# Two passages of a two-block transformer kernel take each chunk through two weight pieces, and sums of squares move from GpSimd to VectorE

## The diff under test

In the two passages each of the eight squares gets a buffer of its own (SQ2, or the free PR2 and PT2), and VectorE adds the eight to two behind the last chunk, in two wide adds; TensorE sums the columns of those two. GpSimd's adds are gone. TensorE takes chunk n through the first weight piece and chunk n-3 through the second. For the norms behind products the last square is no longer added on VectorE but goes to TensorE as it is; Sqrt's table is loaded by a dummy activation ahead of time; the first chunk, or all chunks, read the spread factor from PSUM in place of its copy RR. The order of chunks changes, and the staging of a piece moves before the passage (its VectorE half between the reciprocal and the spread). The staging of the glu projection's third piece moves ahead of the first glu gate. At the end VectorE makes five of the eight outputs and GpSimd three, from inputs that ScalarE has weighed and a second spread of the factor in bank 6. Two semaphores in the second attention are replaced by VectorE's own counter (not shown).

```diff
+            SQ2 = sb("SQ2", [P, DC, S], F32, x)
...
-        def spread_rms(pe, k):
+        def spread_rms(pe, k, bank=7):
 
             pe.wait_ge(rc_ready, k + 1)
             for t in range(T):
-                last = nc.tensor.matmul(ps[:, 7, t * P:(t + 1) * P], RC[:, t:t + 1].to_broadcast([P, P]), ident[:, :],
+                last = nc.tensor.matmul(ps[:, bank, t * P:(t + 1) * P], RC[:, t:t + 1].to_broadcast([P, P]), ident[:, :],
                                         start=True, stop=True)
             last.then_inc(rows_ps, 1)
...
-        ORDER[1], ORDER[2] = (2, 3, 0, 1, 4, 5, 6, 7), (5, 6, 3, 4, 0, 1, 2, 7)
+        ORDER[1], ORDER[2] = (0, 2, 3, 5, 6, 1, 4, 7), (0, 5, 6, 3, 4, 1, 2, 7)
 
         WO_BANK = (4, 5, 2, 3, 6, 1, 0, 4)
 
-        TOTAL = {2: CG[:, 0, :], 5: PR2[:, 0, 0, :]}
-
-        def pool_gather(pool, k):
-
-            total = TOTAL[k]
-            for m in range(1, DC):
-                pool.wait_ge(sq_ready, 8 * k + m + 1)
-                pool.wait_ge(sq_used, 8 * k + m - 1)
-                nc.gpsimd.tensor_tensor(total, total, SQ[:, m % 2, :], ALU.add).then_inc(sq_used, 1)
+        def own_square(k, n):
+
+            if k == 2:
+                return SQ2[:, n:n + 1, :]
+            return PR2[:, n // 2, n % 2:n % 2 + 1, :] if n < 4 else PT2[:, n // 2 - 2, n % 2:n % 2 + 1, :]
+
+        def add_squares(dve, k):
+
+            a, b = ((SQ2[:, 0:4, :], SQ2[:, 4:8, :]) if k == 2 else
+                    (PT2[:, :, :, :], PR2[:, 0:2, :, :]))
+            dve.wait_ge(sq_ready, 8 * k + 8)
+            nc.vector.tensor_tensor(a, a, b, ALU.add).then_inc(sq_used, 1)
+            a, b = ((SQ2[:, 0:2, :], SQ2[:, 2:4, :]) if k == 2 else
+                    (PT2[:, 0, :, :], PT2[:, 1, :, :]))
+            dve.wait_ge(sq_used, 8 * k + 1)
+            nc.vector.tensor_tensor(a, a, b, ALU.add).then_inc(sq_used, 5)
+
+        def two_squares(pe, k):
+
+            pe.wait_ge(sq_used, 8 * k + 6)
+            for n in range(2):
+                sq = SQ2[:, n, :] if k == 2 else PT2[:, 0, n, :]
+                column_sums(sq, n == 0, n == 1).then_inc(sq_used, 1)
 
         def add_gathered(pe, k, total=None):
 
-            pe.wait_ge(sq_used, 8 * k + 7)
-            column_sums(TMP[:, 1, :] if total is None else total, True, True).then_inc(sq_used, 1)
+            total = TMP[:, 1, :] if total is None else total
+            if k == 0:
+                pe.wait_ge(sq_used, 7)
+                column_sums(total, True, True).then_inc(sq_used, 1)
+                return
+            pe.wait_ge(sq_used, 8 * k + 6)
+            column_sums(total, True, False).then_inc(sq_used, 1)
+            pe.wait_ge(sq_ready, 8 * k + 8)
+            column_sums(SQ[:, 1, :], False, True).then_inc(sq_used, 1)
...
                 scaled_hi(act, j, m, name)
-                square_in(act, k, n, n % 2, hT[:, m:m + 1, :], total=TOTAL[k].unsqueeze(1))
+                nc.scalar.activation(own_square(k, n), hT[:, m:m + 1, :], ACT.Square).then_inc(sq_ready, 1)
 
         def normed_input_dve(dve, j, name, post):
 
...
             act.wait_ge(ms_ready, k + 1)
             nc.scalar.activation(RC[:, :], RC[:, :], ACT.Sqrt).then_inc(rt_ready, 1)
 
-        def rms_rest(dve, k, eps=EPS):
+        IN_PSUM = (1, 3, 4, 7)
+
+        RR_COPY = {0: 1, 1: 2, 2: 3, 3: 4, 5: 5, 6: 6}
+
+        def rms_rest(dve, k, eps=EPS, between=None):
             dve.wait_ge(sq_used, 8 * k + 8)
             nc.vector.tensor_scalar(RC[:, :], ps[:, 7, 0:T], 1.0 / D, eps, ALU.mult, ALU.add).then_inc(ms_ready, 1)
             dve.wait_ge(rt_ready, k + 1)
             nc.vector.reciprocal(RC[:, :], RC[:, :]).then_inc(rc_ready, 1)
+            if between:
+                between()
             dve.wait_ge(rows_ps, k + 1)
-            nc.vector.tensor_copy(RR[:, :], ps[:, 7, :]).then_inc(rr_ready, 1)
-            dve.wait_ge(rr_ready, k + 1)
+            if k not in IN_PSUM:
+                nc.vector.tensor_copy(RR[:, :], ps[:, 7, :]).then_inc(rr_ready, 1)
+                dve.wait_ge(rr_ready, RR_COPY[k])
 
         def y_bank(m):
 
...
 
         def post_chunk(dve, j, n, m, name, y):
 
-            nc.vector.scalar_tensor_tensor(TMP[:, n % 2, :], y, col(name, m), RR[:, :], ALU.mult,
+            nc.vector.scalar_tensor_tensor(TMP[:, n % 2, :], y, col(name, m), RR[:, :] if n and j < 2 else ps[:, 7, :], ALU.mult,
                                            ALU.mult).then_inc(post_tmp, 1)
+            if n == 0 and j < 2:
+                nc.vector.tensor_copy(RR[:, :], ps[:, 7, :]).then_inc(rr_ready, 1)
+                dve.wait_ge(rr_ready, RR_COPY[2 * j + 1])
             dve.wait_ge(post_tmp, 8 * j + n + 1)
             nc.vector.tensor_tensor(hT[:, m, :], hT[:, m, :], TMP[:, n % 2, :], ALU.add).then_inc(h_ready, 1)
...
+            if new in (1, 3):
+                two_pieces(pe, ph, new, norm)
+                return pairs(pe, ph, body, 1)
...
+        LAG = 3
+
+        def two_pieces(pe, ph, new, norm):
+
+            weights_ready(pe, ph, 0, 0)
+            bank_ready(pe, ph, 1)
+            for n in range(DC + LAG):
+                if n < DC:
+                    k = ORDER[new][n]
+                    pe.wait_ge(in_lo, 8 * new + n + 1)
+                    for s in range(2):
+                        ins = product(ps[:, ring(ph, s), :], 0, 8 * s + k, 1, AH[:, k:k + 1, :], AL[:, k:k + 1, :],
+                                      start=n == 0, stop=n == DC - 1)
+                        if n == DC - 1:
+                            ins.then_inc(seg_done, 1)
+                if n == LAG:
+                    weights_ready(pe, ph, 0, 1)
+                    bank_ready(pe, ph, 3)
+                    if ph == "up":
+                        pe.wait_ge(h_ready, 5)
+                if n >= LAG:
+                    k = ORDER[new][n - LAG]
+                    for s in range(2):
+                        ins = product(ps[:, ring(ph, 2 + s), :], 1, 8 * s + k, 1, AH[:, k:k + 1, :], AL[:, k:k + 1, :],
+                                      start=n == LAG, stop=n == DC + LAG - 1)
+                        if n == DC + LAG - 1:
+                            ins.then_inc(seg_done, 1)
+                if n == DC - 1:
+                    two_squares(pe, norm)
+                if n == DC + 1:
+                    spread_rms(pe, norm)
...
+        def root_table():
+
+            nc.scalar.activation(col("lneps"), col("eps"), ACT.Sqrt)
+
         def wo_act(act):
+            root_table()
...
-                    if m:
+                    if 0 < m < DC - 1:
                         gather(dve, 1, m, m % 2)
...
                 if last:
                     rms_root(act, 3)
                 stage_hi(act, "down", m, 1, last)
+            root_table()
             down_chunks(act, chunk)
 
         def down_dve(dve):
                     nc.vector.tensor_copy(YX[:, :].unsqueeze(1), bank).then_inc(y0_saved, 1)
                 if not last:
                     stage_lo(dve, "down", m, 1, last)
-                if not isinstance(m, int) or m:
+                if not last and (not isinstance(m, int) or m):
                     gather(dve, 3, m, par)
...
-                    pe.wait_ge(h_ready, 8 + 2)
+                    pe.wait_ge(h_ready, 8 + 3)
...
                 nc.scalar.activation(GP[:, b, :], ps[:, ring("ple", 2 * b + 1), :], ACT.Tanh, scale=0.5).then_inc(e_gate, 1)
+                if m == DC - 1:
+                    root_table()
                 if m < DC - 1:
                     stage_hi(act, "ple", i, b, m >= 6)
...
-                if m:
+                if 0 < m < DC - 1:
                     gather(dve, 4, m, b)
...
                 nc.scalar.activation(SQ[:, b, :], SQ[:, b, :], ACT.Tanh, scale=0.5).then_inc(glu_gate, 1)
-                stage_hi(act, "glu", i, b, i == 1)
+                if c:
+                    stage_hi(act, "glu", i, b, i == 1)
                 products(5)
...
-                stage_lo(dve, "glu", i, b, i == 1)
                 if c:
+                    stage_lo(dve, "glu", i, b, i == 1)
...
+        OUT_DVE, OUT_POOL = (0, 1, 3, 5, 7), (2, 4, 6)
+        OUT_TMP = (CG[:, 0, :], CG[:, 1, :], CV[:, 0, :])
+
         def out_dve(dve):
-            for m in range(DC):
-                nc.vector.scalar_tensor_tensor(hT[:, m, :], hT[:, m, :], col("final", m), RR[:, :], ALU.mult,
+            for m in OUT_DVE:
+                nc.vector.scalar_tensor_tensor(hT[:, m, :], hT[:, m, :], col("final", m), ps[:, 7, :], ALU.mult,
                                                ALU.mult).then_inc(out_ready, 1)
+
+        def out_act(act):
+
+            for n, m in enumerate(OUT_POOL):
+                nc.scalar.mul(OUT_TMP[n], hT[:, m, :], col("final", m)).then_inc(out_weighed, 1)
+            act.wait_ge(rows_ps, 9)
+            nc.scalar.activation(RR[:, :], ps[:, 6, :], ACT.Copy).then_inc(out_weighed, 1)
+
+        def out_pool(pool):
+            pool.wait_ge(out_weighed, len(OUT_POOL) + 1)
+            for n, m in enumerate(OUT_POOL):
```

(50 more changed lines are left out.)

## The program it belongs to

```python
def rmsnorm(x, w):                        # mean of squares over the 1024 features of a token
    return x * rsqrt(mean(x * x, -1) + 1e-6) * w

# first block
mixed = (g_a * (ya @ w_a2d) + g_b * (yb @ w_b2d)) @ w_o
h = h + rmsnorm(mixed, norm_mix_post)                   # norm 1
f = rmsnorm(h, norm_ffn_pre) @ w_up                     # norm 2
f = causal_dwconv(f, conv_ffn) + conv_ffn_b
f_gate, f_val = split(f, 2)
f = (gelu(f_gate) * f_val) @ w_down
h = h + rmsnorm(f, norm_ffn_post)                       # norm 3
e = (p @ w_ple) * sigmoid(h @ w_ple_gate)
h = h + rmsnorm(e, norm_ple_post)                       # norm 4

# second block
u = rms_norm(h, mix_norm_g_2)                           # norm 5
q, k, v, glu_a, glu_g = split(u @ w_in_2)
mixed = concat(moba_attention(q, k, v), conformer_conv(glu_a, glu_g))
h = h + mixed @ w_out_2
u = rms_norm(h, ffn_norm_g_2)                           # norm 6
h = h + (silu(u @ w_gate_2) * (u @ w_up_2)) @ w_down_2
return rms_norm(h, final_norm_g_2)                      # norm 7
```

## Baseline

| quantity | value |
|---|---|
| time, median of three runs (lowest to highest) | 1684.36 us (1683.1 to 1684.42) |
| the profiled execution: time, span | 1682.95 us, 1681.2 us |
| TensorE busy | 1565.5 us (93%) |
| VectorE busy | 898.1 us (53%) |
| ScalarE busy | 643.2 us (38%) |
| GpSimd busy | 246.3 us (15%) |
| mean granted TensorE clock, share of full speed | 0.962 |

### Its profile

How to read it: one execution, slowest core, us unless ns; L and a number is a source line. 1 busy time by engine, 2 the same in 40 slices (tenths; PEclk the granted TensorE clock), 3 DMA queues, 4 the chain that set the end, 5 groups by cost and what they waited for, 6 DMA issues and landing times. The chain is left out here.

```text
span 1681.2 us, 20702 instructions
## 1 busy us (share of the span) xinstructions
PE 1565.5 (93%) x7886; PEld 1279.8 (76%) x7886; DVE 898.1 (53%) x1291; ACT 643.2 (38%) x919; POOL 246.3 (15%) x204
## 2 busy tenths in 40 slices
PE   7996998999999979999999979789879999999997
PEld 5786996966888858888888857577548888888885
DVE  5745245576444358777742264777765544444323
ACT  5442522255223334444432233355454443343221
POOL 0003400087000020000000000368730000000000
PEclk9987999999999989999999979899979999999998
DMA  5210004100223312222222213122011232222231
GB/s 201 75 63 0 2 1 178 55 20 2 76 94 108 102 47 100 100 100 100 81 89 87 100 60 122 52 101 76 25 51 52 99 100 100 100 100 69 87 103 67
DMA packets 22690, 132.10 MB, mean 79 GB/s; under 512 B 2512, under 2 KB 2896, under 8 KB 12768
## 3 DMA queue, kind: packets, MB, share of 16 engines
q1 hardware_dynamic: 20960, 123.48, 21.1%
q0 software_dynamic: 800, 6.36, 1.0%
q10 hardware_dynamic: 864, 1.36, 0.2%
HBM read 129.09 MB, written 2.10 MB: 78 GB/s over the span
## 5 line engine op out<-in xcount | busy, mean ns | idle before, releaser
L305 PE MATMUL ps<-AH,whi 128*128 128x512 f32 x1280 | 511.2, 399 | 58.0 <-DVE AL L387 20.4
L307 PE MATMUL ps<-AH,wlo 128*128 128x512 f32 x1280 | 504.5, 394 | 0.0
L306 PE MATMUL ps<-AL,whi 128*128 128x512 f32 x1280 | 504.5, 394 | 0.0
L292 DVE TENSOR_TENSOR wlo<-raw,whi 128x2048 fp32r<-128x2048 f32 (+4 forms) x126 | 252.7, 2006 | 272.6 <-ACT whi L285 272.3
L305 PEld LDWEIGHTS ps<-AH,whi 128*128 128x128 f32 x1280 | 244.0, 191 | 121.5 <-issue 22.2
L307 PEld LDWEIGHTS ps<-AH,wlo 128*128 128x128 f32 x1280 | 244.0, 191 | 51.7
L306 PEld LDWEIGHTS ps<-AL,whi 128*128 128x128 f32 x1280 | 244.6, 191 | 49.6 <-issue 0.2
L285 ACT ACTIVATE whi<-raw 128x2048 fp32r<-128x2048 f32 (+4 forms) x126 | 210.6, 1671 | 169.2 <-PE ps L307 169.2
L305 PE MATMUL ps<-HH,whi 128*128 128x512 f32 x352 | 136.9, 389 | 0.0
L306 PE MATMUL ps<-HL,whi 128*128 128x512 f32 x352 | 136.9, 389 | 0.0
L307 PE MATMUL ps<-HH,wlo 128*128 128x512 f32 x352 | 136.9, 389 | 0.0
(11 more groups left out here) (353 smaller groups left out, 2030.6 us busy)
## 6 DMA issues: line engine op xcount, KB each, us to landing
raw<-wstream SPq DMA_DIRECT2D x74, 1024.0 KB, 4.8
raw<-wstream SPq DMA_DIRECT2D x32, 704.0 KB, 3.8
raw<-wstream SPq DMA_DIRECT2D x16, 768.0 KB, 3.9
raw<-wstream SPq DMA_DIRECT2D x8, 640.0 KB, 3.8
hT<-xT SPq DMA_DIRECT2D x4, 512.0 KB, 7.9
W1k<-w1k_d POOLq DMA_DIRECT2D x1, 2048.0 KB, 10.3
W1v<-w1v_d POOLq DMA_DIRECT2D x1, 2048.0 KB, 15.9
raw<-wstream SPq DMA_DIRECT2D x2, 512.0 KB, 3.3
```

Of the source, the lines that this page charges most:

```text
L292: nc.vector.tensor_tensor(WL[b][:, 0:n], RAW[b][:, 0:n], WH[b][:, 0:n].bitcast(F32), ALU.subtract).then_inc(w_lo_done, 1)
L305: nc.tensor.matmul(out_, WH[b][:, w], xh[:, k, :], start=start and k == 0, stop=False)
L306: nc.tensor.matmul(out_, WH[b][:, w], xl[:, k, :], start=False, stop=False)
L307: last = nc.tensor.matmul(out_, WL[b][:, w], xh[:, k, :], start=False, stop=stop and k == n - 1)
```

## Expected

TensorE was to become the limit in the passages from the fourth chunk on. Gains of 7 us per passage, about 3 for norms and perhaps 1 for outputs made 18, less 2 for handovers: 1668 us, range 1661 to 1676.

## On the chip

The kernel needs nearly the same time, 0.31% less.

The changed kernel took 1679.21 us (median; 1678.15 to 1680.97) against 1684.42 us for the kernel before beside it: ratio 0.9969, 95% interval 0.9959 to 0.9978. That is 5.2 us faster, where 16 were forecast. The profiled execution took 1678.15 us, with a span of 1676.3 us.

The account below looks back on a forecast made before the run.

Parts of the forecast that it names:

- the norms' chains: Norms behind products: each loses a VectorE add of 0.69 us, the last a 0.69 us copy; about 3 us over four.
- the outputs: End of the kernel: outputs on GpSimd give perhaps 1 us, as they wait for a second spread.
- GpSimd's adds slow VectorE, and without them TensorE becomes the limit: Both passages: an AL takes 1.76 us beside GpSimd's adds; without them, two pieces per chunk, TensorE limits from the fourth chunk.
- In the passage to glu 10.4 us can go, and 7 us of them are kept: Passage before glu: 34.7 us for two pieces that need 24.2; 7 us taken as gain, earlier convolution products included.
- The other passage, norm 1 to the up projection, has the same form and gives 7 us: Passage from norm 1 to the up projection: by the same form as the one before glu, 7 us gained.
- Two us off for handovers: Whole kernel: 2 us taken off the 18 us of summed gains for handovers.
- the third weight piece can be staged only behind the norm: Passage before glu: third piece staged only behind first piece and norm, one reason not all 10.4 us is kept.
- The case that I gave for a slower kernel: Both passages: TensorE's clock stays low or third piece's weights come late; gains lost, some 4 us added, 1688 us; chance 0.03.

## Afterwards

### Why the prediction was wrong: TensorE's gain in the passages was not handed on

The main cause of the measured outcome is the place of the norm's column sums and spread in TensorE's queue. In the changed kernel TensorE finishes the passages 5 and 9.9 us earlier, but VectorE, which must have the spread factor before it can free a bank or stage the next weights behind it in its own order, starts RR, its copy of the factor, only 1.45 and 5.8 us earlier. With the same work and only the sums and the spread moved up by one and two steps in TensorE's order, the kernel took 1672.44 us instead of 1679.21 us. Of these 6.8 us, 4.4 are the earlier factor in the two passages, and some 2.1 an operation of VectorE that no longer met one of GpSimd behind RR. Of the 10.8 us that were missing against the forecast, the move brought back 6.8, these 2.1 by chance; most of the rest is the norms' chains and the outputs, which gave 0.1 us instead of 4.

- **GpSimd's adds slow VectorE, and without them TensorE becomes the limit.** Right. VectorE's slow operations fell from 1.76 to 0.74 us, its chunks from 2.6 to 2.05 us, and TensorE had no wait inside either passage. With GpSimd's sums put back, a VectorE operation with one operand in PSUM took 0.73 us beside GpSimd's adds; before the change, with both in SBUF, it took up to 1.77 us. The Trainium skill, page "SBUF — State Buffer", section "Who interferes with whom", says of the engines that "only the shared port pair causes contention, and it's an exclusive lock", between VectorE and GpSimd; these rows agree, as the operation that became longer had both operands in SBUF.
- **In the passage to glu 10.4 us can go, and 7 us of them are kept.** The size of TensorE's part was right: from its first matmul to the end of both pieces the passage took 34.7 us before and 27.1 us after. The step that failed is the next one, from TensorE's end to the kernel's end. Behind the passage TensorE waited 4.93 us, where it had waited 5.09 us before, and its wait in the convolution behind the glu projection grew from 2.83 to 6.42 us. From the first matmul to RR the passage gained 3.5 us, and at the end of the convolution's chain 2.75 us were left of them.
- **The other passage, norm 1 to the up projection, has the same form and gives 7 us.** Wrong twice. It took 32.7 us before, not 34.7, as its products stood in PSUM already and VectorE needed 2.3 us per chunk there; and of the 6.1 us by which TensorE got through it faster, the down projection saw 1.44 us at its end, as RR came 1.45 us earlier. With the sums and the spread moved up, the down projection ended 1.8 us earlier still, as RR did (both counted from the last square of norm 1).
- **Two us off for handovers.** This was the mis-sized term. TensorE got through the two passages 6.1 and 7.6 us faster, together 13.7 of the 14 us forecast. From the first matmul of a passage to RR the gains were 2.35 and 3.5 us. So the handovers kept 7.9 us, not 2. I had seen that the third weight piece can be staged only behind the norm, and charged it as small. The case that I gave for a slower kernel, the third piece's weights late in both passages, came true in part: in the passage to glu they were ready 1.65 us after TensorE had run dry, and the PSUM bank that it needed was read out only 3.1 us after that, behind the factor too. That took gain away, but it did not make the kernel slower than before.
- **Shorter chains of the norms, about 3 us; outputs on GpSimd, 1 us.** Together they gave 0.1 us. Norm 1: from its last square to TensorE's first matmul 9.65 us before, 10.36 after, since TensorE now waits for the third update of hT instead of the second. Norm 3: 26.06 and 26.05 us from its last square to the next gate, by the same later start and a longer stretch at the lower clock behind it. Norm 4: 11.90 and 11.04 us from the last gate to the first matmul. Norm 6, whose last square the change also hands to TensorE, cost 0.9 us more: its column sums run twice (0.95 and 1.03 us, where there was one of 0.95), on TensorE, which did not wait for VectorE's add before. The end: 14.61 and 13.74 us, as the copy and the add are gone, but GpSimd's three outputs end 2.7 us behind VectorE's five. On the table load, the chain behind the gate ahead of norm 4 shows why so little came of it: Sqrt's load of 1.28 us ran beside VectorE's add and the column sums before, and stands ahead of the last square now.

So where did the 5.2 us come from? From the parts that the forecast counted for little. With GpSimd's sums and one piece per chunk put back, and the rest of the change kept, the kernel took 1678.72 us. In that kernel the passage to glu starts 1.9 us earlier than before, VectorE takes 2.31 us per chunk instead of 2.62, with the operation that reads the factor from PSUM at 0.73 us beside GpSimd, and the second piece is staged before the passage: RR comes 4.6 us earlier. Neither two pieces per chunk (1678.92 us without) nor the sums on VectorE (1680.95 us without) changes this by more than 2 us.

What stays open: how much each of these remaining parts gives by itself was read from traces and not tried one by one. The price of VectorE's overlap with GpSimd behind RR was read from traces too. Whether the two passage parts are worth anything once the spread is early is not resolved by the times (1672.44 us with both, 1673.82 us with neither). In the traces they add nothing in the passage to glu (23.06 us from its first matmul to RR with both, 23.13 us with neither). From the last square of norm 1 to that of norm 3 it took 376.8 us with both and 379.6 us with neither, so in the passage to up TensorE's earlier end may pay once the factor is early.

### What to carry to other kernels

When an engine is relieved, follow the result that the next stage needs, not the end of the engine's work: here it was the column sums and a spread of eight matmul records of about 1 us. In the passage to glu they stood in TensorE's queue for 3.5 and 2.1 us with their inputs ready, behind products that nobody waited for yet. A small matmul that feeds a scalar chain belongs as early in TensorE's order as its input allows, with products placed to cover the chain. Price a handover by tracing it to the first instruction of the next stage on each engine; a flat deduction hides the term that decides.

### What the runs showed of the hardware that was not expected

- A VectorE operation on 128x4 elements took 2.30 us (0.16 us elsewhere) when GpSimd was masking the bias at the time, and 2.12 us in the kernel before. It ended with GpSimd's operation each time: at 1086.97 and 1090.36 us, where the masking ended at 1086.95 and 1090.33. The masking itself took 3.51 us where a 2.29 us operation of VectorE was under way at its start, and 2.39 us in the kernel before.
- TensorE ran at half clock (granted clock 0.50, the level of 1.2 GHz) at the start of each passage, behind 3.7 to 6.4 us without matmuls. In the passage to up that stretch lasted 3.0 us before and 3.9 us in the changed kernel, where TensorE had no wait in it. Behind norm 3 the granted clock was 0.63 from TensorE's first matmul to the next gate before (981.42 to 998.81 us), and 0.54 in the changed kernel (980.62 to 997.36 us). There VectorE was done with its last AL 0.86 us sooner after the last square of norm 3, but the gate came no sooner (26.05 us after that square, 26.06 before).
